# An adaLN block with an mLSTM mixer on eight cores: second query weights in three parts around the last modulation pieces, own columns modulated first, gate products behind the queries, small loads and the Silu moved

**Trace summary.** One profiled execution on the slowest core, in us unless ns is written; L12 is line 12 of the kernel. 1 busy time (PEld: TensorE's weight loads), 2 busy tenths in 40 slices (PEclk: granted clock), 3 DMA queues, 4 the chain that ended last, 5 costly groups with the idle time before them and its releaser, 6 DMA issues.

```text
span 296.9 us, 3687 instructions; the slowest of 8 cores (284.3 to 296.9 us)
## 1 busy us (share of the span) xinstructions
PE 268.9 (91%) x1384; PEld 217.0 (73%) x1384; DVE 198.5 (67%) x256; ACT 143.4 (48%) x186; POOL 17.3 (6%) x41
## 2 busy tenths in 40 slices
PE   0677788899999999999999998999999999999980
PEld 0564555884578889888888776888888888888860
DVE  0686111296717899899773497797679766976644
ACT  5694614950311102466002667768555865577333
POOL 8002000200400010010000000000000000000000
PEclk9979999999799999999999999888888888888886
DMA  7999999999999999999489999999999999900001
GB/s 171 301 344 338 344 341 334 343 342 311 321 332 324 322 333 342 347 338 306 161 262 328 327 338 323 308 357 331 339 341 343 353 286 327 332 32 0 0 0 71
DMA packets 15233, 83.82 MB, mean 282 GB/s; under 512 B 2380, under 2 KB 2540, under 8 KB 7408
## 3 DMA queue, kind: packets, MB, share of 16 engines
q1 hardware_dynamic: 14112, 81.95, 82.9%
q0 software_dynamic: 960, 1.63, 2.2%
q10 hardware_dynamic: 144, 0.01, 0.0%
HBM read 83.04 MB, written 0.52 MB: 281 GB/s over the span
## 4 chain that ended last, share of the span: by engine, by line
PE 79%; DMA 11%; SPq 6%; DVE 1%; issue 1%; ACT 1%; ACTq 0%
PE B L931 39%; DMA raw<-stream 11%; PE B L1089 11%; PE B L1064 10%; PE B L1036 5%; PE B L1112 5%; SPq L342 3%; PE B L1027 3%; SPq L359 2%; PE B L987 1%; PE B L1133 1%; PE B L1083 1%; PE B L1191 1%; SPq L339 1%; PE B L1053 1%
## 5 line engine op out<-in xcount | busy, mean ns | idle before, releaser
L639 DVE TENSOR_TENSOR low<-raw,high 128x2048 fp32r<-128x2048 f32 x37 | 83.7, 2286 | 15.9 <-ACT high L456 15.9
L456 ACT CAST high<-raw 128x2048 fp32r<-128x2048 f32 x37 | 69.5, 1910 | 13.9 <-PE B L1064 9.2
L931 PE MATMUL B<-high,h2H 128*128 128x512 f32 x88 | 38.9, 442 | 1.1 <-DVE h2L L886 1.1
L931 PE MATMUL B<-low,h2H 128*128 128x512 f32 x88 | 37.8, 429 | 0.0
L931 PE MATMUL B<-high,h2L 128*128 128x512 f32 x88 | 37.8, 429 | 0.0
L1089 PE MATMUL B<-PT,xn 128*128 128x256 f32 x144 | 31.5, 380 | 0.0
L1064 PE MATMUL B<-U,xT 128*128 128x256 f32 (+1 forms) x144 | 31.2, 379 | 0.0
L1064 PEld LDWEIGHTS B<-U,xT 128*128 128x128 f32 x144 | 27.4, 190 | 4.1 <-issue 0.5
L1089 PEld LDWEIGHTS B<-PT,xn 128*128 128x128 f32 x144 | 27.3, 190 | 4.1 <-issue 0.5
L667 DVE SCALAR_TENSOR_TENSOR acc<-rest,cact,acc 128x1024 f32<-128x1024 f32 x22 | 28.2, 1280 | 1.7 <-DVE acc L667 0.5
L942 PE MATMUL B<-ident,xn 128*128 128x128 f32 x72 | 12.8, 337 | 12.7 <-DVE xn L694 12.6
(11 more groups left out here) (174 smaller groups left out, 353.3 us busy)
## 6 DMA issues: line engine op xcount, KB each, us to landing
raw<-stream SPq DMA_DIRECT2D x49, 1024.0 KB, 19.5
rest<-ada_rest SPq DMA_DIRECT2D x24, 512.0 KB, 19.1
ada<-ada_first SPq DMA_DIRECT2D x8, 1024.0 KB, 25.2
xn<-x SPq DMA_DIRECT2D x9, 512.0 KB, 12.0
gate<-ada_gates SPq DMA_DIRECT2D x4, 1024.0 KB, 12.0
nwb<-norm_w POOLq DMA_DIRECT2D x1, 512.0 KB, 9.3
x_own<-x POOLq DMA_DIRECT2D x2, 256.0 KB, 9.6
fwb<-final_w POOLq DMA_DIRECT2D x1, 512.0 KB, 11.3
```

What stands on the lines that cost most here:

```text
L456: nc.scalar.copy(highs[i][:], raws[i][:]).then_inc(w_H, 1)
L639: nc.vector.tensor_tensor(lows[i][:], raws[i][:], highs[i][:].bitcast(F32), ALU.subtract).then_inc(w_L, 1)
L931: ins = nc.tensor.matmul(out_ap, lhs[a], rhs[b], start=first and i == 0, stop=last and i == 2, skip_group_check=True)
```

**Starting point.**

- measured times: 316.45 us (315.07 to 317.61)
- span of the profiled execution, slowest core (5): 296.9 us
- spans of the eight cores: 284.3 to 296.9 us
- median of die 0, and its granted clock: 285.4 us, 0.982
- median of die 1, and its granted clock: 291.9 us, 0.942
- busy: TensorE, DVE, ScalarE, GpSimd: 91%, 67%, 48%, 6%
- mean DMA rate: 282 GB/s
- gates(7) on TensorE (L973, L975): from 52.98 to 53.67 us
- scaling of the queries on DVE (L712): from 56.59 to 57.28 us
- last decay row on DVE (L747) ends, its transposes (L1047) start: 71.69 us, 73.59 us
- first matmul on the weights WQ + 1: 51.89 us

**Reference program.**

```python
c_act = silu(c)
mod = c_act @ ada_w + ada_b
sh1, sc1, g1, sh2, sc2, g2 = split(mod, 6)
h = rms_norm(x) * (1.0 + sc1) + sh1
q, k, v, o, gates = split(h @ w_in)                 # 4 heads, q and k 128 wide, v 256
gates = 15 * tanh((gates + b_if) / 15)
log_i, log_f = gates_i, log_sigmoid(gates_f)
hc = mlstm_chunkwise(q, k * 128 ** -0.5, v, log_i, log_f)
y = (rms_norm(hc) * norm_w * sigmoid(o)) @ w_out
x = x + g1 * y
h = rms_norm(x) * (1.0 + sc2) + sh2
x = x + g2 * swiglu(h, w_gate_up, w_down)
return rms_norm(x) * final_w
```

**Modification.** The second query weights are loaded in three parts with a semaphore each: k 4 and 5 behind piece 5, k 6 and k 7 behind piece 7. The modulation of each k-tile becomes two instructions, the first 256 columns (with the core's own positions) and the other 896; queries wait for the first only, gates for both. Queries 4 go from piece 7 to piece 6, queries 5 and 6 stand with piece 7, and queries 7 stand ahead of gates 7. The load of c goes behind the first four slots of x, and the Silu behind the last square; the bias load goes from ScalarE's queue to GpSimd's, which starts its small loads when slot 1 of x is in and counts them all on one semaphore.

```diff
--- before.py
+++ after.py
@@ -83,7 +83,12 @@
 ROWS_AFTER = 4
 
 GATES_WITH = {2: (0,), 3: (1, 2), 4: (3,), 5: (4,), 6: (5,), 7: (6,)}
-Q_WITH = {3: (0, 1), 4: (2,), 5: (3,), 7: (4,)}
+Q_WITH = {3: (0, 1), 4: (2,), 5: (3,), 6: (4,), 7: (5, 6)}
+
+LAST_QUERIES = ((0, 2), (2, 3), (3, 4))
+OWN_COLS = 2 * P
+
+FEW = 16 * (2 * NQUAD + 3)
 
 ROWS_WITH = {1: 3, 2: 2, 3: 2, 4: 2, 5: 2, 6: 2, 7: 2}
 
@@ -211,20 +216,21 @@
         def sem(name):
             return ctx.enter_context(nc.semaphore(name))
 
+        lq_in = [sem(f"last_queries_in{i}") for i in range(len(LAST_QUERIES))]
         x_in = [sem(f"x_in{s}") for s in range(NSLOT)]
-        c_in, b1_in, wg_in, bif_in, mask_in, nw_in = (sem(n) for n in ("c_in", "b1_in", "wg_in", "bif_in", "mask_in", "nw_in"))
+        c_in, wg_in, few_in, nw_in = (sem(n) for n in ("c_in", "wg_in", "few_in", "nw_in"))
         af_in = [sem(f"ada_first_in{i}") for i in range(KD)]
         ar_in = [sem(f"ada_rest_in{i}") for i in range(RESTS)]
         gt_in = [sem(f"ada_gates_in{i}") for i in range(2)]
-        ab_in = [sem(f"ada_bias_in{i}") for i in range(2)]
+        ab_in = sem("ada_bias_in")
         it_in = [sem(f"item_in{i}") for i in range(NSEM)]
         xo_in, fw_in, out_done = sem("x_own_in"), sem("final_w_in"), sem("out_done")
         set_ok, const_ok, c_act, b1_ok = sem("set_ok"), sem("const_ok"), sem("c_act"), sem("b1_ok")
         ms_ok, sd_ok, rstd_ok, xn_ok = sem("ms_ok"), sem("sd_ok"), sem("rstd_ok"), sem("xn_ok")
         xt_mm, xt_act, xt_dve = sem("xt_mm"), sem("xt_act"), sem("xt_dve")
         a0_mm, rows0_ok, mod1_mm, mod1_ok = sem("ada0_mm"), sem("rows0_ok"), sem("mod1_mm"), sem("mod1_ok")
-        m_x, slot_ok, small_ok, vn_ok, t_in = sem("modulated"), sem("slot_ok"), sem("small_ok"), sem("vn_ok"), sem("tanh_rows_in")
-        border_ok, wgc_ok, br_in, b2_mm = sem("border_ok"), sem("wgc_ok"), sem("bias_rows_in"), sem("b2_mm")
+        m_own, m_x, slot_ok, small_ok, vn_ok, t_in = sem("modulated_own"), sem("modulated"), sem("slot_ok"), sem("small_ok"), sem("vn_ok"), sem("tanh_rows_in")
+        border_ok, wgc_ok, b2_mm = sem("border_ok"), sem("wgc_ok"), sem("b2_mm")
         w_H, w_L = sem("w_H"), sem("w_L")
         q_mm, q_ok, g_mm, o_mm, th_ok = (sem(n) for n in ("q_mm", "q_ok", "gates_mm", "o_mm", "th_ok"))
         g_act, rows_ok, row_mm, a_ok, thr_ok = (sem(n) for n in ("gates_act", "rows_ok", "row_mm", "decay_cols_ok", "thr_ok"))
@@ -288,7 +294,15 @@
             return tuple(t[:].rearrange(pattern, **kw) for t in (highs[i], lows[i]))
 
         def wait_raw(eng, i):
-            eng.wait_ge(it_in[i % NSEM], 16 * (i // NSEM + 1))
+            eng.wait_ge(it_in[i % NSEM], 16 * (i // NSEM + (i % NSEM != WQ + 1)))
+
+        def wait_query_weights(eng, k):
+
+            if k < 4:
+                wait_raw(eng, WQ)
+            for part, (first, end) in enumerate(LAST_QUERIES):
+                if first <= k - 4 < end:
+                    eng.wait_ge(lq_in[part], 16)
 
         def wait_low(eng, i):
             eng.wait_ge(w_L, NTH[i])
@@ -354,16 +368,25 @@
                 sp.wait_ge(ar_ok, NREST + 2 * j - 2)
                 sp.dma_start(g2_in[j % 2][:], ada_gates[j].rearrange("p (r n) -> p r n", r=2)).then_inc(gt_in[j % 2], 16)
 
-            sp.dma_start(craw[:], c_col).then_inc(c_in, 16)
+            def last_queries(part):
+
+                ks = slice(LAST_QUERIES[part][0] * HALF, LAST_QUERIES[part][1] * HALF)
+                sp.dma_start(raws[WQ + 1][:, ks], stream[WQ + 1][:, ks]).then_inc(lq_in[part], 16)
+
             for s in range(NSLOT):
                 sp.dma_start(xn[:, s, :], x[s]).then_inc(x_in[s], 16)
+                if s == 3:
+                    sp.dma_start(craw[:], c_col).then_inc(c_in, 16)
             first(0)
             sp.dma_start(wg_raw[:], w_gates).then_inc(wg_in, 16)
             for k in range(1, KD):
                 first(k)
                 if k == 3:
                     load(WQ)
-            load(WQ + 1)
+                if k == 5:
+                    last_queries(0)
+            last_queries(1)
+            last_queries(2)
             for i in range(WK, WV):
                 load(i)
             for n in range(NREST):
@@ -395,19 +418,21 @@
                                     pattern=[[-1, P]], channel_multiplier=1).then_inc(const_ok, 1)
             nc.gpsimd.affine_select(out=firsts[:], in_=firsts[:], compare_op=ALU.not_equal, fill=1.0, base=0,
                                     pattern=[[-QUAD, NQUAD]], channel_multiplier=1).then_inc(const_ok, 1)
+            pool.wait_ge(x_in[1], 16)
+            pool.dma_start(b1[:], ada_first_b).then_inc(few_in, 16)
+            pool.dma_start(brow[:], ada_rest_b[0:2, :].rearrange("m (d p) -> (m d) p", p=P)).then_inc(few_in, 16)
             for j in range(NQUAD):
                 for m in range(2):
                     r = QUAD * j + (1 - m) * NH
-                    pool.dma_start(bcol[r:r + NH, :], b_if[m * NH:(m + 1) * NH, :]).then_inc(bif_in, 16)
-            pool.dma_start(V[0:NH, :], chain_mask.to_broadcast([NH, NA + NB])).then_inc(mask_in, 16)
-            pool.dma_start(brow[:], ada_rest_b[0:2, :].rearrange("m (d p) -> (m d) p", p=P)).then_inc(br_in, 16)
+                    pool.dma_start(bcol[r:r + NH, :], b_if[m * NH:(m + 1) * NH, :]).then_inc(few_in, 16)
+            pool.dma_start(V[0:NH, :], chain_mask.to_broadcast([NH, NA + NB])).then_inc(few_in, 16)
 
             nc.gpsimd.memset(wgc[:], 0.0).then_inc(wgc_ok, 1)
             pool.wait_ge(wgc_ok, 1)
             pool.wait_ge(wg_in, 16)
             for m in range(2):
                 nc.gpsimd.tensor_copy(wgc[:, :, (1 - m) * NH:(2 - m) * NH], wg_raw[:, :, m * QUAD:m * QUAD + NH]).then_inc(wgc_ok, 1)
-            pool.wait_ge(mask_in, 16)
+            pool.wait_ge(few_in, FEW)
             nc.gpsimd.tensor_scalar(slot_at[0:1, :], V[0:1, P:(len(MIXED) + 1) * P:P], float(CH), None, ALU.mult).then_inc(slot_ok, 1)
             nc.gpsimd.tensor_scalar(VN[0:NH, :], V[0:NH, :], MASKED, -MASKED, ALU.mult, ALU.add).then_inc(vn_ok, 1)
 
@@ -415,7 +440,7 @@
 
                 nc.gpsimd.memset(acc[2 + m][:], 0.0).then_inc(ar_zero, 1)
                 pool.wait_ge(ar_zero, m + 1)
-                pool.dma_start(acc[2 + m][0:1, :], ada_rest_b[2 + m:3 + m, :]).then_inc(ab_in[m], 16)
+                pool.dma_start(acc[2 + m][0:1, :], ada_rest_b[2 + m:3 + m, :]).then_inc(ab_in, 16)
 
             def causal(s, ch, at_ok):
 
@@ -444,9 +469,6 @@
 
         @block.scalar
         def _(act):
-            act.dma_start(b1[:], ada_first_b).then_inc(b1_in, 16)
-            act.wait_ge(c_in, 16)
-            nc.scalar.activation(cact[:], craw[:], ACT.Silu).then_inc(c_act, 1)
             act.wait_ge(set_ok, 3)
             nc.scalar.activation(sd[:, 11:12], eps[:, 0:1], ACT.Sqrt)
 
@@ -475,15 +497,22 @@
                 square(s)
                 if s >= 2:
                     keep_xT(s - 2)
+            act.wait_ge(c_in, 16)
+            nc.scalar.activation(cact[:], craw[:], ACT.Silu).then_inc(c_act, 1)
             keep_xT(NSLOT - 2)
             keep_xT(NSLOT - 1)
+
+            def modulate(k, cols, done):
+                nc.scalar.activation(xT[:, k, cols], xT[:, k, cols], ACT.Identity, scale=mod1[:, 2 * k:2 * k + 1],
+                                     bias=mod1[:, 2 * k + 1:2 * k + 2]).then_inc(done, 1)
+
             for k in range(KD):
                 if k == 0:
                     act.wait_ge(xt_act, NSLOT - len(DVE_BOTH))
                     act.wait_ge(xt_dve, NSLOT + len(DVE_BOTH))
                 act.wait_ge(mod1_ok, k + 1)
-                nc.scalar.activation(xT[:, k, :], xT[:, k, :], ACT.Identity, scale=mod1[:, 2 * k:2 * k + 1],
-                                     bias=mod1[:, 2 * k + 1:2 * k + 2]).then_inc(m_x, 1)
+                modulate(k, slice(0, OWN_COLS), m_own)
+                modulate(k, slice(OWN_COLS, NP), m_x)
 
 
 
@@ -662,7 +691,7 @@
                     nc.vector.tensor_scalar(acc[m][:], row, cact[:, 0:1], None, ALU.mult).then_inc(ar_ok, 1)
                     return
                 if r == 0:
-                    dve.wait_ge(ab_in[m - 2], 16)
+                    dve.wait_ge(ab_in, 32)
                 dve.wait_ge(ar_ok, n)
                 nc.vector.scalar_tensor_tensor(acc[m][:], row, cact[:, r:r + 1], acc[m][:], ALU.mult, ALU.add).then_inc(ar_ok, 1)
 
@@ -672,9 +701,6 @@
                 for _ in range(count):
                     add_rest(rest_left.pop(0))
 
-            dve.wait_ge(b1_in, 16)
-            scale1 = b1[:].rearrange("p (k m) -> p k m", m=2)[:, :, 0:1]
-            nc.vector.tensor_scalar(scale1, scale1, 1.0, None, ALU.add).then_inc(b1_ok, 1)
             dve.wait_ge(const_ok, 5)
             nc.vector.tensor_reduce(sel[:], firsts[:], mybir.AxisListType.X, ALU.add).then_inc(small_ok, 1)
 
@@ -694,11 +720,14 @@
                 nc.vector.tensor_scalar(xn[:, s, :], xn[:, s, :], rstd[:, s:s + 1], None, ALU.mult).then_inc(xn_ok, 1)
                 if s >= 1:
```

(19 more changed lines are left out.)

**Outcome.** Slower: a run takes 1.7% more time than it did.

The changed kernel takes 320.87 us (319.18 to 321.31) beside 316.02 us for the kernel before: ratio 1.0172, interval 1.0129 to 1.0216. It is slower by some 5 us, outside the range of the prediction. In some executions the cores of one die have a lower granted clock and take some per cent longer; every ratio here is of the executions without this, and the microseconds given with a ratio in the experiments are worked out from it, so that they can differ by some tenths from the difference of the medians. On another chip, with a higher granted clock, the two kernels took 294.63 us and 289.01 us: ratio 1.021 (1.0185 to 1.0234), which is 6.1 us.

The account below looks back on a forecast made before the run. Transfers, then TensorE, were taken to bound this stretch: U tiles start 1.2 us earlier, but the third 1.4 us later; most of that, less a little for an earlier piece 7, gives 1.0 us, 317.4 us, range 315.0 to 319.6.

Parts of the forecast that it names:

- The gates behind the queries hold the copies of U, and the third U tile waits.: U tiles: gates 7 behind queries 5 to 7 delay ScalarE's first copy; TensorE stands still from about 58.1 to 60.7 us.
- The Silu falls into time spent waiting for transfers.: Early stretch: the moved Silu, like the split modulation and small loads, falls into transfer waits; no cost was put on it.
- Piece 7 is 1.1 us late: Last modulation piece: weights ahead cost 1.5 us, x loads start 0.4 us earlier; its columns end near 52.3, not 51.24 us.
- The U tiles start 1.2 us earlier.: Start of the U tiles on TensorE, behind queries 5 to 7: near 56.1 us, 1.2 us earlier than before.
- The third U tile starts 1.4 us late.: Third U tile on TensorE: waits for ScalarE's first copy, ending near 60.7 us; starts 1.4 us after its earlier 59.27.
- The decay rows on DVE stay behind TensorE's work.: DVE row chain: done 1.9 us before its transposes, it stays behind TensorE's work.
- Most of the delay of the third U tile goes to the end.: From the third U tile to the kernel's end: most of the 1.4 us stays, leaving 1.0 us, 317.4 us.

**Why the prediction was wrong.**

It said 317.4 us, 1 us slower; the kernel took 320.87 us beside 316.02. The direction and the place were right, the size was not.

The main cause of the loss is the move of the Silu, which the prediction put at nothing. ScalarE makes the gate functions (Tanh, Exp, Ln) ahead of its copies of the U tiles, and the third U tile waits for the first copy. The late Silu puts a table load of 1.28 us between Tanh and Exp, on this chain; TensorE stands still for 3.1 us in the midst of the U tiles, and on most cores runs at half clock behind it. The second cause is the order: the gate products of the last k-tile stand behind queries. With that order alone put into the kernel before (four queries ahead of the gates there, three in the changed kernel), all loads in their old place, it took 1.0052 times as long (1.0028 to 1.0077), 1.5 us; with the Silu moved as well 1.0184 (1.0159 to 1.0208), 5.3 us. So the table load came to 3.8 us of the 6.1 that the whole change cost on the same chip (1.021), and both together to 5.3. The other way round, with the table with Exp loaded early in the changed kernel, 2.3 us of loss were left (one execution), again 3.8 less; with the order taken back too it was 1.9 us (1.0064).

- *The gates behind the queries hold the copies of U, and the third U tile waits.* Right, and it is the wait that the loss turns on. Forecast was a standstill of 2.6 us; the trace has 3.1 us.
- *The Silu falls into time spent waiting for transfers.* This step failed. Its own 0.21 us do, but not what it leaves behind. In the kernel before, the table loaded for Tanh, in time that was nearly free, also held Exp. After the late Silu its table is still loaded; Tanh is in it, Exp is not, and so the load falls between the two, on the chain. It makes the standstill 1.29 us longer in the mean of the cores (3.44 against 2.15 us), in two kernels that differ only in the place of the Silu, and with the clock behind the standstill it came to 3.8 us. The Trainium skill, "ScalarE: Activation LUTs", section "Table sets: the hidden batching unit", says that tables are loaded as sets of functions, that Exp and Tanh share one, and that Tanh is also in another whose anchor is the sigmoid. The order of loads in the traces agrees with a set that holds Tanh and not Exp: behind the Silu no load stands ahead of Tanh, and one ahead of Exp.
- *Piece 7 is 1.1 us late (0.5 MB more ahead of it at 340 GB/s, less 0.4 us for x loads that start earlier).* This was mis-sized twice. Piece 7 lands 2.1 us late in the mean of the cores (51.7 against 49.6 us): the last slot of x lands at 20.5 us in both kernels, so the earlier start gave nothing, and the transfers dip where the first part of the weights is loaded (201 GB/s from 42 to 44 us on core 5, 348 before). Why a part of an item goes at a lower rate stays open. And its products start 3.0 us late (53.07 against 50.07 us), on no core waiting for the transfer, where six of eight did before. The sum took the transfer for the limit of the last piece, and left out that TensorE had been given the 1 us of queries 4 to do ahead of it: its products start 1.4 us behind the landing (0.4 before), and with this order taken back and the loads left only 0.1 and 0.2 us behind it, in two traces. Three cores are also at half clock near 50 us in the trace of the changed kernel, which makes their piece 1.1 to 1.3 us later.
- *The U tiles start 1.2 us earlier.* Wrong, as piece 7 and with it the last queries are late: 2.1 us later on core 5 (59.39 against 57.33), 1.0 us in the mean of the cores. So there was no gain at the start to set against the rest.
- *The third U tile starts 1.4 us late.* It is 4.2 us late in the mean. On core 5, of the 3.8 us between the forecast 60.7 us and 64.49, 2.5 are the late Tanh (58.48 for 55.9) and 1.3 the table load.
- *The decay rows on DVE stay behind TensorE's work.* Right: they end 1.5 to 4.3 us ahead of their transposes on every core of the changed kernel's second trace.
- *Most of the delay of the third U tile goes to the end.* From the first score product on it did, but the granted clock was left out of the sum. Of the mean 4.4 us by which the first score product is later, 1.0 is the later start of the U tiles, 3.1 the standstill, 1.6 the half clock in the U tiles, and 1.3 is given back later, where the kernel before has a stretch at half clock more often (six of eight cores from 77 to 80 us on, against two here). On the slowest core the half clock costs 2.8 us (8.58 for 5.82 us of matmuls).

What stays open is the last 1 us: with order, table and place of the weights taken back the kernel was still 1.0038 times as long (1.0012 to 1.0065). The split modulation may have a part in it, as ScalarE now takes 1.63 us instead of 1.35 us for each k-tile and the gate products wait for its second half; neither it nor the small loads were tried alone.

**What to carry to other kernels.**

Before an activation is moved, write down ScalarE's functions in their new order with their tables: a load may turn up at another function, on a chain, far from the one that was moved. What TensorE gains by a change of its order is lost when its results feed the engine that empties its banks; count from the last product that this engine needs to its first copy. And a wait of TensorE should be priced together with the clock behind it.

**What the runs showed of the hardware.**

- The clock behind a standstill. In five kernels with a standstill of at most 1.9 us in the U tiles, or none, no core (of 40) had a lower clock in the tiles behind it. With 2.1 to 2.2 us four of eight had it, with 3.1 to 3.5 us 22 of 32 (four traces). It is granted 0.50 there for 3.4 to 6.8 us, the lower of its two levels (1.2 and 2.4 GHz). So 1.3 us more of waiting, from one table load, came to 3.8 us in the time. A standstill is not the only thing ahead of the lower level: in the kernel before, six of eight cores have it for 3.4 to 6.8 us from 77 to 80 us on, behind the small products of the decay rows, without such a wait. The Trainium skill, "TensorE: Matmul & The Clock Gate", section "HAM oscillation — how this bites in real kernels", describes matmuls that start at the low clock behind waits for transfers. The traces here agree for a wait on ScalarE: on 26 of 40 cores with a wait of 2.1 us or more, the matmuls behind it run at half rate.
- Functions that share a table: Tanh runs without a load behind Silu's table and behind Exp's, Exp does not behind Silu's. A load takes 1.28 us on every core, and the next function starts 0.01 to 0.02 us behind it.
- A megabyte loaded in parts: where half of it goes as a part, the transfers of the 2 us from 42 to 44 us fall to 188 to 260 GB/s on seven of eight cores (328 to 381 before), and with the parts behind piece 7 the dip is there (207 GB/s on core 5).
